# Prompt attention in a one-core decode step: the stage of scores, bias and maximum moved from one step ahead of the transposes to two

## What was changed

One core, one file, three lists of work. TensorE does `scores(1)` ahead of the first step and `scores(n + 2)` in step n. ScalarE begins step n with `scale(n + 1)`, then copies the values' result where there is one, and then does `exps(n + 2)`; before, it did `exps(n + 1)`, `scale(n + 1)` and copied the values' result late in the step. VectorE begins step n with `factor(n + 1)`, and after `keep(n)` does `logits(n + 2)`; `logits(1)` joins `logits(0)` ahead of the first step. The buffers stay as they are, and no operation is added or dropped.

```diff
             pe.wait_ge(own_read, 1 + START)
             scores(0)
+            scores(1)
             for n in range(N):
                 br, q = n // HALF_N, n % HALF_N
                 if n and n % NCH == 0:
                     values(n // NCH - 1)
                 turn(n)
-                if n + 1 < N:
-                    scores(n + 1)
+                if n + 2 < N:
+                    scores(n + 2)
                 if q < NB:
                     turn_keys(br, 2 * q)
@@ scalar
             exps(0)
             scale(0)
+            exps(1)
             for n in range(N):
                 br, q = n // HALF_N, n % HALF_N
                 if n + 1 < N:
-                    exps(n + 1)
                     scale(n + 1)
+                if n and n % NCH == 0:
+                    keep_values(n // NCH - 1)
+                if n + 2 < N:
+                    exps(n + 2)
                 if n % 2 == 0:
                     keep_modulation(n // 2)
                 if q < NB:
@@
                 if n < G:
                     a.wait_ge(c_turned, n + 1 + START)
                     a.activation(pcT[:, n], pCT, ACT.Copy).then_inc(c_kept, 1)
-                if n and n % NCH == 0:
-                    keep_values(n // NCH - 1)
@@ vector
             logits(0)
+            logits(1)
             for kv, mask in enumerate((K_LE, K_GT)):
@@
             for n in range(N):
                 br, q = n // HALF_N, n % HALF_N
+                if n + 1 < N:
+                    factor(n + 1)
                 keep(n)
-                if n + 1 < N:
-                    logits(n + 1)
+                if n + 2 < N:
+                    logits(n + 2)
                 if q < NB:
                     keep_keys(br, 2 * q)
-                if n + 1 < N:
-                    factor(n + 1)
                 if n % 2:
                     modulation(n // 2)
```

## The program it belongs to

```python
def _win_branch(qw, kvw, qpos, kpos, rel):
    dist = qpos[:, :, None] - kpos[:, None, :]
    valid = (dist >= 0) & (dist < NSA_WINDOW) & (kpos[:, None, :] >= 0)
    bias = rel[_t5_bucket(dist)].astype(jnp.float32).reshape(dist.shape + (NSA_KV, NSA_G))
    bias = jnp.transpose(bias, (0, 3, 4, 1, 2))
    logits = jnp.einsum('bnqkgd,bnskd->bnkgqs', qw, kvw[:, :, :, 0],
                        preferred_element_type=jnp.float32) * NSA_SCALE + bias
    p = jax.nn.softmax(jnp.where(valid[:, None, None], logits, NEG_INF), axis=-1)
    return jnp.einsum('bnkgqs,bnskd->bnqkgd', p.astype(qw.dtype), kvw[:, :, :, 1])
...
    gt = jax.nn.sigmoid(gates).reshape(B, T, 3, NSA_KV, NSA_G, 1)
    o = gt[:, :, 0] * o_cmp + gt[:, :, 1] * o_sel + gt[:, :, 2] * o_win
```

## Where the time went without the edit

| quantity | value |
|---|---|
| time before, median of 3 (lowest to highest) | 1700.77 us (1699.65 to 1703.47) |
| profiled execution: time, span | 1699.88 us, 1698.0 us |
| mean granted TensorE clock, whole span | 0.943 of full speed |
| TensorE matmul busy, whole span | 1547.2 us (91%) |
| VectorE, ScalarE busy, whole span | 805.6 us (47%), 516.2 us (30%) |
| the 32 steps of the attention | about 828 to 1103 us of the span |

### Profiler output for the unedited kernel

One profiled execution on the slowest core, in us unless ns is written; L12 is line 12 of the kernel. 1 busy time (PEld: TensorE's weight loads), 2 busy tenths in 40 slices (PEclk: granted clock), 3 DMA queues, 4 the chain that ended last, 5 costly groups with the idle time before them and its releaser, 6 DMA issues. The chain is left out here.

```text
span 1698.0 us, 27466 instructions
## 1 busy us (share of the span) xinstructions
PE 1547.2 (91%) x11083; PEld 1360.8 (80%) x11083; DVE 805.6 (47%) x1524; ACT 516.2 (30%) x883; POOL 152.3 (9%) x178
## 2 busy tenths in 40 slices
PE   3999999999999989696898998989988999999996
PEld 2599999999999976586544544589978999999995
DVE  1146667667756534342444344354446444443224
ACT  3244333433433221000233233343333222222222
POOL 0003122222312203000000000000002000000000
PEclk9889999999999989687698999999989999999997
DMA  6532441342233163792333442462221233323221
GB/s 186 149 82 66 113 119 29 104 122 81 60 106 125 57 181 100 204 285 69 100 99 120 129 131 92 153 246 75 97 77 50 75 110 99 100 75 103 69 69 51
DMA packets 237556, 184.99 MB, mean 109 GB/s; under 512 B 8902, under 2 KB 229727, under 8 KB 237241
## 3 DMA queue, kind: packets, MB, share of 16 engines
q1 hardware_dynamic: 215946, 168.51, 32.9%
q10 hardware_dynamic: 21488, 14.79, 2.8%
HBM read 168.80 MB, written 23.04 MB: 113 GB/s over the span
## 5 line engine op out<-in xcount | busy, mean ns | idle before, releaser
L772 PE MATMUL dn_pg<-proj_xh,dn_wh 128*128 128x260 f32 x960 | 202.6, 292 | 13.2 <-DVE dn_wl L1113 13.2
L772 PE MATMUL dn_pg<-proj_xl,dn_wh 128*128 128x260 f32 x960 | 199.3, 289 | 0.0
L772 PE MATMUL dn_pg<-proj_xh,dn_wl 128*128 128x260 f32 x960 | 199.2, 289 | 0.0
L772 PEld LDWEIGHTS dn_pg<-proj_xh,dn_wh 128*128 128x128 f32 x960 | 148.5, 190 | 14.9 <-DVE dn_wl L1113 14.9
L2546 PE MATMUL ff_ps<-ff_xh,mixers_ff_wh 128*128 128x266 f32 x704 | 146.0, 289 | 12.1 <-DVE ff_xl L2684 7.6
L772 PEld LDWEIGHTS dn_pg<-proj_xh,dn_wl 128*128 128x128 f32 x960 | 148.7, 190 | 0.0
L772 PEld LDWEIGHTS dn_pg<-proj_xl,dn_wh 128*128 128x128 f32 x960 | 148.6, 190 | 0.0
L2546 PE MATMUL ff_ps<-ff_xh,mixers_ff_wl 128*128 128x266 f32 x704 | 145.4, 288 | 0.0
L2546 PE MATMUL ff_ps<-ff_xl,mixers_ff_wh 128*128 128x266 f32 x704 | 145.0, 288 | 0.0
L2546 PEld LDWEIGHTS ff_ps<-ff_xh,mixers_ff_wh 128*128 128x128 f32 x704 | 111.5, 191 | 13.2 <-DVE ff_xl L2684 8.3
L2546 PEld LDWEIGHTS ff_ps<-ff_xl,mixers_ff_wh 128*128 128x128 f32 x704 | 111.3, 191 | 0.0
(11 more groups left out here) (512 smaller groups left out, 3024.0 us busy)
## 6 DMA issues: line engine op xcount, KB each, us to landing
all_ring<-in_w_gu SPq DMA_DIRECT2D x44, 512.0 KB, 5.1
all_ring<-in_w_in SPq DMA_DIRECT2D x32, 512.0 KB, 8.1
att_ada<-in_w_ada SPq DMA_DIRECT2D x16, 1024.0 KB, 5.3
dn_xs<-in_w_in SPq DMA_DIRECT2D x24, 512.0 KB, 3.9
ff_deep<-in_w_down SPq DMA_DIRECT2D x7, 1408.0 KB, 6.1
fr_ada<-in_w_ada SPq DMA_DIRECT2D x8, 1024.0 KB, 8.7
all_ring<-in_cache_sel_kv SPq DMA_DIRECT2D x64, 128.0 KB, 2.2
all_ring<-in_cache_win_kv SPq DMA_DIRECT2D x16, 512.0 KB, 6.4
```

Of the source, the lines that this page charges most:

```text
L772: last = pe.matmul(pg[:, j, c, 0:HALF], w[:, j, k, :], x[:, k, c * HALF:(c + 1) * HALF], start=(k == 0 and term == 0), stop=(k == KD - 1 a ...
```

## Forecast, written ahead of the run

TensorE was taken to bound the attention, its largest wait being for scaled weights. About 16.5 us of waits go, less new ones leaves 11 to 12, plus 4 for the clock: about 16 us, so 1685 us (1677 to 1694).

## Measured

Faster: a run takes 0.83% less time than it did.

The changed kernel takes 1686.43 us (median; 1682.59 to 1689.51) against 1700.26 us before: ratio 0.9917, 95% interval 0.9891 to 0.9943, or 14 us less. A second comparison of the same two kernels gave 0.9929 (0.9909 to 0.9949).

A forecast was written before the change was run, and what follows sets the result against it.

The forecast's parts named there:

- the chain from scores to scaling: Attention, ten of 32 steps: TensorE's transposes wait 19.9 us for scaled weights; a further step removes about 16.5 us.
- the distance: Attention: giving the chain from scores to scale a whole further step should have scaled weights ready before nearly every step.
- the first wait: Ahead of step 0: the 3.34 us wait stays and grows about 1 us, for step 1's bias addition and maximum.
- the weights of the 8 samples' own attention: Each half of the attention: transposes of the samples' weights come too early and wait, estimated 2 us per half.
- 4 us for work that would no longer run at half clock: Attention behind the long waits: about 14 us at half clock could give back up to 7 us; 4 counted.
- 11 to 12: TensorE's waits in the attention: net shrinkage in us, after the first step's and the samples' weights' added waits.
- The other side: Attention: samples' keys and values no sooner, or VectorE delays copies; waits change name, clock falls, about 1705 us; slower 0.03.

## Review

### Why the prediction was right

The prediction was 1685 us (1677 to 1694), and 1686.4 us was measured.

**The main cause.** Before, TensorE stood idle for 19.9 us in ten steps until ScalarE had scaled the softmax weights that it was to transpose. With scores, maximum and exponentials two steps ahead, and with factor (the reciprocal of the row's sum times the gate) and scaling moved to the front of their engines' lists, nine of those ten waits are gone, 16.6 us; the tenth, ahead of the first step, is 2.9 us. This step of the prediction, that the chain from scores to scaling was the limit and a further step would cover it, held.

**The distance needs both orders.** The prediction credited the distance and did not speak of the orders. With both orders put back and the distance kept, the kernel took 0.9986 of the time before (0.9970 to 1.0003). With VectorE's order alone put back it was 0.9976, with ScalarE's alone 1.0000. Each engine works through its list in order, so the scaling of step n + 1, ready or not, stood behind the exponentials of step n + 2, and these behind its scores, which TensorE starts only after the turn of step n (the transposes of its weights). The waits for scaled weights, without the first, were 12.0, 7.2 and 12.6 us. With ScalarE's order put back a factor was ready at 910.9 us and its scaling started at 918.0 us, behind those exponentials. The Trainium skill states for VectorE and ScalarE a strict first-in-first-out queue (TensorE: Matmul & The Clock Gate, section "Architectural detail: the array is 16× 32×32, not 1× 128×128"); the trace agrees, with 7.1 us between the two. The orders without the distance were not run; but in the longest wait of the kernel before, logits, exponentials, factor and scaling of one step followed on each other (910.96 to 915.92 us) without another step's work between them, so a new order had nothing to move there.

**The start cost less than said.** The prediction let the first wait grow by 1 us, for the bias addition and maximum of step 1. TensorE's idle time ahead of the first turn grew by 0.39 us, from one wait of 3.34 us to two of 0.85 and 2.88 us; the first of these is there because the scores have one buffer, so that the scores of step 1 wait for the logits of step 0. The first turn does come 2.46 us later (7.00 in place of 4.54 us after the first scores), but 2.07 us of that are the scores of step 1, which the kernel before did behind this turn.

**The waits that took their place.** For the weights of the 8 samples' own attention I estimated a wait of 2 us in each half; it is 1.39 us. Missing from the sum was the wait for VectorE's copy of the samples' keys: it stands behind the logits of step n + 2, which in four of the eight waiting steps has 512 keys where step n + 1 had 384. Those waits grew from 0.78 to 1.32 us, the others from 0.28 to 0.39 us, 4.2 to 6.8 us in all. The factor at the head of VectorE's list is not the reason: with VectorE's order put back these waits were 6.8 us as well.

**The clock.** I counted 4 us for work that would no longer run at half clock, a choice below a bound of 7 us that came from a stretch of the first half alone. With TensorE merely kept at work in the two long waits of each half, and the chain as long as before (7.00 and 6.99 us from one turn to the next), the stage lost 7.0 us in one trace and 7.2 us in another, and the time was 0.9945 and 0.9967 of the time before. That is what the clock cost behind those waits: the scores behind the longest one took 1.88 us in place of 3.37 us (granted clock 1.00 in place of 0.55), and the next turn came 2.1 us sooner. The Trainium skill tells how idle gaps of TensorE bring its clock down and make the work behind them pay too (TensorE: Matmul & The Clock Gate, section "HAM oscillation — how this bites in real kernels"); the rows behind the wait of 4.51 us agree. The changed kernel kept less of it, 4.3 us in its first trace and 2.2 us in its second. Part of the rest went behind the new wait for the samples' weights: the matmuls of the modulation took 5.31 us in place of 3.62 us once in the first trace, and 5.31 and 4.97 us in the second, which is 1.7 and 3.0 us. The last 1 and 2 us or so were not traced to single places.

**The sum, corrected.** The stage from the first scores to the end of the last transpose, before and in two traces of the changed kernel (length, busy time of TensorE, its weight loads, VectorE, ScalarE and GpSimd, clock, DMA):

```profile
826.02:1109.09 283.07, 258.06 (x1101) 136.71 (x1101) 112.64 (x245) 91.42 (x241) 0.00 (x0) 0.95 0.37 119
824.48:1092.54 268.06, 253.75 (x1101) 133.45 (x1101) 111.42 (x245) 92.33 (x241) 0.00 (x0) 0.97 0.39 126
822.66:1092.80 270.14, 255.86 (x1101) 134.52 (x1101) 111.34 (x245) 91.88 (x241) 0.00 (x0) 0.96 0.39 125
```

TensorE's idle time, length less busy time, fell from 25.0 to 14.3 us in both, by 10.7 us; the prediction had 11 to 12. From the single waits it is 16.6 - 0.4 - 2.8 - 2.6 = 10.8 us. The same 1101 matmuls took 4.3 and 2.2 us less, at a higher granted clock; the prediction had 4. Together that is 15.0 and 12.9 us, and the median time fell by 13.8 us. So the two parts of the sum were right in kind and about in size, the idle time partly by luck: the start and the samples' weights were put 1.8 us too high, which made up for most of the 2.6 us of the key copies that were put at nothing.

**The other side did not come.** The way to 1705 us was that the samples' keys and values arrive no sooner, or that VectorE delays its copies, and the waits only change name. The keys and values were in time: no wait of TensorE in the attention after the change is for a transfer. The delayed copies did come, but at 2.6 us against the 16.6 us that went.

### What to carry to other kernels

Running a stage further ahead paid in full here only when nothing of the further step stood, in any engine's list, ahead of what the next step still needed; one engine's old order lost most of the gain. So put the late, short work (here factor and scaling) first in the step and the early, long work behind it. A wait of TensorE that is followed by half clock is worth more than its length; price it with the work behind it, or measure the clock's part alone by giving TensorE idle work there. When a change moves work across the point from which you measure, compare idle time with idle time and busy time with busy time: here the first turn came 2.46 us later, of which 2.07 us were work done earlier and no cost. And look at what else shares the engine that now does a larger block earlier: here the key copies paid 2.6 us.

### What the runs showed of the hardware

The same wait of 1.39 us, at the same place of the same program, was followed by full clock in one execution and by a lower clock in another. The wait for the samples' weights of the second half, first in the first trace of the changed kernel:

```profile
1046.65 0.46 PE L1815 MATMUL att_pL<-all_consts,att_lr 64*128 64x64 f32 x4 [1.39 <-DVE att_lr L2003]
1047.04 3.62 PE L1764 MATMUL att_pX<-att_ada,all_cT 128*9 128x256 f32 x16
```

and in the second:

```profile
1045.34 0.68 PE L1815 MATMUL att_pL<-all_consts,att_lr 64*128 64x64 f32 x4 [1.39 <-DVE att_lr L2003]
1045.95 4.97 PE L1764 MATMUL att_pX<-att_ada,all_cT 128*9 128x256 f32 x16
```

Sixteen matmuls of one shape take 3.62 us in the one, at a granted clock of 1.00, and 4.97 us in the other, at 0.72 on average. In the first half the same wait was followed by 5.31 us in both. The stage from the first turn is 2.1 us longer in the second trace, of which this place gives 1.35 us; so part of the difference between these two executions comes from where the clock falls.
